# Two decoder layers on one core: the query latent's norm moved into the exponentials' scale, the cache latent's panels first, cache pages issued between the heads' weights

## The chip, the cores and the metric

The program runs on one core of a Trainium2 chip. It uses five engines: TensorE (matmuls; its weight loads are listed apart), VectorE, ScalarE, GpSimd and SyncE, whose queue here issues nearly all DMAs. The metric is the device time of one execution in microseconds (us), lower is better.

## The reference, cut to what matters

Two layers run over 512 prompt tokens and 64 sample tokens (8 sequences of 8), 576 columns in all. Layer 0 has multi-head latent attention between two feed-forward halves; layer 1 has an mLSTM in its place. The change touches the attention of layer 0 alone:

```python
z = h @ w_in                                    # 1024 -> 384 query, 256 cache, 32 rope columns
cq = rmsnorm(z[..., :Q_RANK], g_q)              # query latent
ckv = rmsnorm(z[..., Q_RANK:Q_RANK + KV_RANK], g_kv)   # cache latent, also an output
kr = rope(z[..., Q_RANK + KV_RANK:], pos)       # rope key, also an output
q = einsum('btr,rhd->bthd', cq, w_uq)           # 16 heads of 64 + 32
q_nope, q_rope = q[..., :64], rope(q[..., 64:], pos)
q_abs = einsum('...qhd,rhd->...qhr', q_nope, w_uk)
s = einsum(q_abs, ckv) + einsum(q_rope, kr)     # times MLA_SCALE, causal mask, softmax
o = einsum(softmax(s), ckv)                     # then w_uv and w_out
```

The sample tokens attend to 16 cached pages of 128 tokens each (per sequence, through a page table) and to their own new tokens. A norm divides each token's row by its root mean square, which is one factor per token; the scores of a token are linear in its query, so this factor can be applied to the query or to the scores.

## The kernel before

All activations are kept transposed: channels on the 128 partitions, the 576 tokens as columns. A weight panel is 128 output channels wide. Each panel is loaded into one of four slots of `raw`, split by ScalarE (`upper`, line 1572) and GpSimd (`lower`, line 1535) into a high and a low part in `whi` and `wlo` (two slots), and multiplied by `products` (line 1863): per chunk of 128 input channels six matmuls, high by high, high by low, low by high, each in two column spans. A panel with eight chunks is 48 matmuls. Results alternate between two PSUM places (`slot`). Semaphores count panels used (`panel_used`), results taken (`tile_taken`), parts ready (`whi_ready`, `wlo_ready`). The order on every engine is the order of the code.

Attention, layer 0 (`mla_loads`, `mla_lowers`, `mla_acts`, `mla_dves`, `mla_pes`):

- Six latent panels (`PM` to `PM + 5`): three of the query latent, two of the cache latent, one with the rope columns. VectorE scales each result by the token's norm `r` into `zc` (line 426) and adds up squares in `acc` (lines 432, 433). TensorE sums `acc` over the partitions by a matmul with ones (`sums`, line 1884), ScalarE takes the root (`root`, line 1578), VectorE the reciprocal (`rms`, line 1686). This is done for the layer's norm after panel 0, for the query latent after panel 3 (then `zc` is scaled, line 437, and split into `cqh` and `cql`, lines 328 and 442), and for the cache latent within panel 5 (then `ckv` is scaled, line 449).
- TensorE turns `ckv` and the rope key `krT` to token order in five tiles (line 632), VectorE copies them to `ckt` (lines 458, 459), from which they are stored as outputs and used for the samples.
- Heads in eight pairs (line 713 on TensorE): `turn_key_weights`, `query(h + 1)`, `scores` of both heads, `pair_values`, `absorbed` (sample queries into `QA`), `turn_probs(h)`, `query(h + 2)`, `turn_probs(h + 1)`, `keys(p + 1)`; `pair_outputs` of a pair opens the next. VectorE: `rope_query`, `row_maxima` of both heads, `normalise(h)`, copies, `normalise(h + 1)`, copies. ScalarE: `softmax_exp` of both heads (line 331).
- SyncE's queue (line 259 on): weights of heads 0 to 3; `w_uv`; then, when the rope key is ready, 16 rope pages and 12 cache pages of sample sequence 0, each with a register load of its page number; then the weights of heads 4 to 15 (line 275), each even head when TensorE has finished with the slot; then the output stores. GpSimd's queue issues the rope pages of sequences 1 to 7.
- The sample sequences follow, then the output projection.

Of the kernel before, what the change touches and what calls it, by code (L numbers as in the profile page):

```python
# [7 lines left out]
ACT = mybir.ActivationFunctionType  # L8
ALU = mybir.AluOpType
# [5 lines left out]
P = 128  # L15
# [9 lines left out]
NTT = 5  # L25
# [54 lines left out]
def hybrid_step(nc, ins, outs):  # L80
    I = ins
    with ExitStack() as ctx:
        def sem(name):
            return ctx.enter_context(nc.semaphore(name))
# [108 lines left out]
        ckt = mt.put("ckt", [P, NTT, KR + ROPE])  # L193
        PTs = mt.put("PTs", [P, 2, 512])
        krS = mt.put("krS", [P, TS])
        ptab = whole_ptab
        rl, gql = sA, ub
# [20 lines left out]
        zq_ready, cqh_act = sem("zq_ready"), sem("cqh_act")  # L218
# [7 lines left out]
        def rope_pages(q, b):  # L226

            for n in range(NPG):
                at = page(q, b, n)
                q.dma_start(rp[:, b % 2, n % 4, n // 4, :],  # L230
                            I["cache_krope"][0][bass.ds(at, 1), :, :].rearrange("a k r -> (a k) r")).then_inc(rpg[b % 2] if b else rope_first, 16)

        def mla_loads(sp, load):
            w = I["w_mla_in"][0].rearrange("(c p) n -> p c n", p=P)
            sp.dma_start(ptab[0:1, :], I["page_table"].rearrange("(a b) n -> a (b n)", a=1)).then_inc(wuv_ready, 16)
            for m in range(5):
                load(PM + m, 0, lambda d: [(d, w[:, :, m * P:(m + 1) * P], UNIT)])
            last = w[:, :, QR + KR - 64:QR + KR + ROPE]
            load(PM + 5, 0, lambda d: [(d[:, :, 0:96], last, 48),
                                       (d[:, :, 96:112], w[:, :, QR + KR + 16:QR + KR + 32], 32),  # L240
                                       (d[:, :, 112:128], w[:, :, QR + KR:QR + KR + 16], 32)])
            uq = I["w_uq"][0].rearrange("(c p) h d -> p c (h d)", p=P)
# [27 lines left out]
            sp.wait_ge(kr_ready, 1)  # L270
            sp.wait_ge(wuv_ready, 32)
            rope_pages(sp, 0)
            for g in range(3):
                page_group(0, g, 0)
            with sp.Fori(1, 4) as i:
                for k in range(4):
                    head(k, i)

            sp.wait_ge(ct_taken, 2 * NTT)
# [39 lines left out]
        def mla_acts(act, upper, root, square, norm):  # L319
            for k in range(6):  # L320
                upper(PM + 1 + k, 0, 8 if k < 5 else 3)
                if k == 0:
                    root(norm, D); norm += 1
                if k == 4:
                    root(norm, QR, rl); norm += 1
                    for c in range(3):
                        act.wait_ge(zq_ready, c + 1)
                        act.activation(cqh[:, c, :], zc[:, c, :], ACT.Copy).then_inc(cqh_act, 1)
            root(norm, KR, rl); norm += 1

            def softmax_exp(h):

                for n in range(4):
                    act.wait_ge(nm_ready, 4 * h + max(n + 1, 2))
                    act.activation(PP[:, h % 2, QT[n]:QT[n] + (n + 1) * P], score_banks(h % 2)[n], ACT.Exp,
                                   bias=st[:, h % 2, n:n + 1], accum_out=st[:, h % 2, 4 + n:5 + n]).then_inc(ex_ready, 1)
# [17 lines left out]
            upper(PH + 1, 0, 3)  # L354
            query_copy(0)
# [59 lines left out]
        def mla_dves(dve, v, link, rms, added):  # L415
# [7 lines left out]
            link(dve.tensor_scalar(gql[:, 0:3], gn[:, GCOL["q"]:GCOL["q"] + 3], SCALE, None, ALU.mult))  # L423
            for k in range(6):
                dve.wait_ge(panel_used, PM + k + 1)
                dve.tensor_tensor(zc[:, k, :], slot(t0 + k), r[:, :], ALU.mult).then_inc(tile_taken, 1)
                dve.wait_ge(tile_taken, t0 + k + 1)
                if k == 3:
                    rms(rl)
                    link(dve.memset(acc[:, 0:T], 0.0))  # L430
                if k < 5:
                    link(dve.tensor_tensor(sq[:, :], zc[:, k, :], zc[:, k, :], ALU.mult))
                    dve.tensor_tensor(acc[:, 0:T], acc[:, 0:T], sq[:, :], ALU.add).then_inc(acc_done, 1)
                    dve.wait_ge(acc_done, a0 + k + 1)
                if k == 3:
                    for c in range(3):
                        dve.scalar_tensor_tensor(out=zc[:, c, :], in0=zc[:, c, :], scalar=gql[:, c:c + 1], in1=rl[:, :],
                                                 op0=ALU.mult, op1=ALU.mult).then_inc(zq_ready, 1)
                if k == 4:
                    for c in range(3):  # L440
                        dve.wait_ge(cqh_act, c + 1)
                        dve.tensor_tensor(cql[:, c, :], zc[:, c, :], cqh[:, c, :].bitcast(F32), ALU.subtract).then_inc(cq_ready, 1)

            link(dve.tensor_tensor(sq[64:96, :], zc[96:128, 5, :], rope[96:128, :], ALU.mult))
            link(dve.tensor_tensor(krT[64:96, :], zc[64:96, 5, :], rope[64:96, :], ALU.mult))
            link(dve.tensor_tensor(krT[64:96, :], krT[64:96, :], sq[64:96, :], ALU.add))
            rms(rl)
            for c in range(2):
                dve.scalar_tensor_tensor(out=ckv[:, c, :], in0=zc[:, 3 + c, :], scalar=cols(GCOL["kv"] + c),
                                         in1=rl[:, :], op0=ALU.mult, op1=ALU.mult).then_inc(ckv_ready, 1)  # L450
# [3 lines left out]
            for j in range(NTT):  # L454
                n = P if j < 4 else TS
                dve.wait_ge(ct_ready, j + 1)
                b = 2 + j % 2
                dve.tensor_copy(ckt[0:n, j, 0:KR], ps[0:n, b, 0:KR]).then_inc(ct_taken, 1)
                dve.tensor_copy(ckt[0:n, j, KR:KR + ROPE], ps[0:n, b, KR + 64:KR + 96]).then_inc(ct_taken, 1)
            dve.wait_ge(ct_taken, 2 * NTT)  # L460
            dve.memset(st[:, 0, 0:1], 0.0).then_inc(ov_lo, 1)

            def rope_query(h):

                hh = h % 2
                dve.wait_ge(panel_used, PH + h + 1)
                link(dve.tensor_tensor(qtmp[64:96, :], slot(hh)[96:128, :], rope[96:128, :], ALU.mult))
                link(dve.tensor_tensor(Q[64:96, hh, :], slot(hh)[64:96, :], rope[64:96, :], ALU.mult))
                dve.tensor_tensor(Q[64:96, hh, :], Q[64:96, hh, :], qtmp[64:96, :], ALU.add).then_inc(qr_taken, 1)
                dve.wait_ge(qr_taken, h + 1)  # L470
                dst = QA[0:ROPE, 2, :].rearrange("p (t h) -> p t h", h=NH)[:, :, h:h + 1]
                link(dve.tensor_copy(dst, Q[64:96, hh, TP:T].rearrange("p (t a) -> p t a", a=1)))

            def row_maxima(h):

                for n in range(4):
                    dve.wait_ge(sc_ready, 4 * h + max(n + 1, 2))
                    dve.tensor_reduce(out=st[:, h % 2, n:n + 1], in_=score_banks(h % 2)[n], axis=AX.X, op=ALU.max,
                                      negate=True).then_inc(nm_ready, 1)
# [22 lines left out]
            for p in range(NH // 2):  # L502
# [13 lines left out]
                for hh in (0, 1):  # L516
                    dst = QA[:, 0:2, :].rearrange("p c (t h) -> p c t h", h=NH)[:, :, :, h + hh:h + hh + 1]
                    src = ps[:, 4, 256 + 128 * hh:384 + 128 * hh].rearrange("p (c t a) -> p c t a", c=2, a=1)
                    dve.tensor_copy(dst, src).then_inc(qa_taken, 1)
# [94 lines left out]
        def mla_pes(pe, v, products, sums, tiles, xgh, xgl):  # L614
            mm, tr = nc.tensor.matmul, nc.tensor.transpose
            hooks = {5: {6: lambda: sums(2)}}
            for k in range(6):
                pe.wait_ge(tile_taken, T0["mla_in"] + k - 1)
                products(PM + k, 0, 8, xgh, xgl, slot(T0["mla_in"] + k),
                         waits=(lambda n: pe.wait_ge(xg_ready, XG["mix0"] + n + 1)) if k == 0 else None, at=hooks.get(k))  # L620
                if k in (0, 3):
                    sums(8 if k == 0 else 3)
            pe.wait_ge(ckv_ready, 2)
            pe.wait_ge(tile_taken, T0["mla_in"] + 6)
            for j in range(NTT):
                n = P if j < 4 else TS
                b = 2 + j % 2
                if j >= 2:
                    pe.wait_ge(ct_taken, 2 * j - 2)
                for c in range(3):  # L630
                    src = ckv[:, c, j * P:j * P + n] if c < 2 else krT[:, j * P:j * P + n]
                    ins = tr(ps[0:n, b, c * P:(c + 1) * P], src, ident)
                ins.then_inc(ct_ready, 1)
            pe.wait_ge(ov_lo, 1)

            def query(h):

                products(PH + h, 0, 3, lambda n: cqh[:, n, :], lambda n: cql[:, n, :], slot(h % 2),
                         waits=(lambda n: pe.wait_ge(cq_ready, n + 1)) if h == 0 else None)
# [61 lines left out]
            def pair_outputs(p):  # L701
# [8 lines left out]
                ins.then_inc(pv_ready, 1)  # L710
            query(0)
            keys(0)
# [1360 lines left out]
```

## Time and profile before

| | us |
|---|---|
| median of 3 runs | 2667.47 (2667.03 to 2671.84) |
| the profiled execution's time | 2666.7 |
| its span, first to last instruction | 2664.9 |
| TensorE busy | 2585.9 |
| VectorE busy | 1390.8 |
| GpSimd busy | 919.5 |
| ScalarE busy | 647.5 |

The profile is of one execution. In its lines PE is TensorE, PEld its weight loads, DVE VectorE, ACT ScalarE, POOL GpSimd, SP SyncE (SPq its queue); L632 is line 632 of the kernel; times are in us from the span's start unless marked ns. The latent panels, the heads and the samples of layer 0 lie between about 446 and 880 us. The granted clock is that of TensorE as a share of 2.4 GHz.

### The profile page before, as it was taken

The numbers are of one execution on the slowest core, as the hardware profiler recorded it, in microseconds if no ns is written. First come the engines' busy times: TensorE is split into PE (matmuls) and PEld (weight loads), VectorE is DVE, ScalarE is ACT, GpSimd is POOL, SyncE is SP. The second block draws the span as 40 slices with busy tenths as digits, with TensorE's granted clock in tenths as the row PEclk, the third lists the DMA queues.
The fourth block names the chain that finished last, engine by engine and source line by source line (L and its number), as shares of the span: only waits on it lengthen the run. The fifth ranks groups of instructions, "written<-read, shape, count | busy, mean of one in ns | idle before, by whom it ended". The sixth has DMA issues, their size and how long they took to land.

```text
span 2664.9 us, 47391 instructions
## 1 busy us (share of the span) xinstructions
PE 2585.9 (97%) x18487; PEld 2441.4 (92%) x18487; DVE 1390.8 (52%) x1590; ACT 647.5 (24%) x995; POOL 919.5 (35%) x528
## 2 busy tenths in 40 slices
PE   7999999899899999999998999999999899999998
PEld 6999999677566999999998999999997799999998
DVE  5555424778344665553256555433334575554336
ACT  3222112244222122221123222212133222221122
POOL 2343334112330343433333434343322233343342
PEclk9999999899899999999999999999999999999998
DMA  4222223122332223222222222223323222222222
GB/s 132 87 79 86 71 85 89 52 39 56 89 100 75 64 79 87 79 80 77 87 82 87 79 87 80 75 82 92 97 58 99 84 81 86 84 82 73 85 86 70
DMA packets 411260, 215.71 MB, mean 81 GB/s; under 512 B 40597, under 2 KB 408346, under 8 KB 411162
## 3 DMA queue, kind: packets, MB, share of 16 engines
q1 hardware_dynamic: 405078, 209.04, 27.4%
q10 hardware_dynamic: 2500, 3.50, 0.4%
q0 software_dynamic: 3584, 1.84, 0.4%
q8 instruction: 64, 1.05, 0.2%
q14 instruction: 34, 0.28, 0.0%
HBM read 206.57 MB, written 7.76 MB: 80 GB/s over the span
## 4 chain that ended last, share of the span: by engine, by line
PE 93%; DVE 4%; issue 2%; SPq 1%; ACT 0%; POOL 0%; DMA 0%; DVEq 0%; POOLq 0%; ACTq 0%
PE ps L1881 26%; PE ps L1876 26%; PE ps L1878 26%; PE ps L791 2%; PE ps L825 2%; PE ps L666 1%; PE ps L744 1%; PE ps L1365 1%; PE ps L708 1%; PE ps L1377 1%; PE ps L697 1%; PE ps L675 0%; SPq L224 0%; PE ps L809 0%; PE ps L783 0%
## 5 line engine op out<-in xcount | busy, mean ns | idle before, releaser
L1538 POOL TENSOR_TENSOR wlo<-raw,whi 128x1024 fp32r<-128x1024 f32 (+3 forms) x383 | 830.5, 2169 | 1460.7 <-ACT whi L1576 1460.7
L1876 PE MATMUL ps<-xh,whi 128*128 128x320 f32 x3568 | 762.9, 294 | 10.2 <-DVE xl L1703 6.8
L1881 PE MATMUL ps<-xh,wlo 128*128 128x320 f32 x3568 | 761.9, 295 | 0.0
L1878 PE MATMUL ps<-xl,whi 128*128 128x320 f32 x3568 | 759.5, 294 | 0.0
L1576 ACT ACTIVATE whi<-raw 128x1024 fp32r<-128x1024 f32 (+3 forms) x383 | 366.0, 956 | 1495.0 <-PE ps L1881 1476.1
L1876 PEld LDWEIGHTS ps<-xh,whi 128*128 128x128 f32 x3568 | 547.3, 188 | 13.1 <-issue 4.8
L1881 PEld LDWEIGHTS ps<-xh,wlo 128*128 128x128 f32 x3568 | 546.4, 188 | 0.0
L1878 PEld LDWEIGHTS ps<-xl,whi 128*128 128x128 f32 x3568 | 542.7, 188 | 0.0
L1881 PE MATMUL ps<-uh,wlo 128*128 128x320 f32 (+1 forms) x1408 | 300.5, 294 | 0.0
L1878 PE MATMUL ps<-ul,whi 128*128 128x320 f32 (+1 forms) x1408 | 299.3, 294 | 0.0
L1876 PE MATMUL ps<-uh,whi 128*128 128x320 f32 (+1 forms) x1408 | 298.7, 293 | 0.0
L1742 DVE TENSOR_TENSOR sA<-sA,r 128x576 f32<-128x576 f32 x88 | 210.2, 2388 | 79.6 <-ACT sA L1593 79.6
L1751 DVE TENSOR_TENSOR ul<-ub,uh 128x576 f32 x88 | 224.4, 2550 | 12.5 <-DVE uh L1749 3.0
L1759 DVE SCALAR_TENSOR_TENSOR x<-ps,x 128x576 f32 x32 | 24.2, 758 | 383.9 <-PE ps L1881 383.9
L1876 PEld LDWEIGHTS ps<-uh,whi 128*128 128x128 f32 x1408 | 215.7, 188 | 0.0
L1881 PEld LDWEIGHTS ps<-uh,wlo 128*128 128x128 f32 x1408 | 215.4, 188 | 0.0
L1878 PEld LDWEIGHTS ps<-ul,whi 128*128 128x128 f32 x1408 | 213.4, 188 | 0.0
L1745 DVE TENSOR_TENSOR ub<-ps,sA 128x576 f32<-128x576 f32 x88 | 66.7, 758 | 188.8 <-PE ps L1881 188.7
L1740 DVE TENSOR_TENSOR tA<-ps,r 128x576 f32<-128x576 f32 x88 | 66.6, 757 | 164.2 <-PE ps L1881 163.3
L230 POOL DMA_DIRECT2D rp<-in_cache_krope x112 | 60.1, 536 | 100.9 <-issue 100.3
L1703 DVE SCALAR_TENSOR_TENSOR xl<-x,gn,xh (+1 forms) x56 | 82.1, 1475 | 6.1
L1710 DVE TENSOR_SCALAR xh<-x,gn x48 | 67.5, 1407 | 7.7 <-DVE x L1759 5.1
(329 smaller groups left out, 2317.0 us busy)
## 6 DMA issues: line engine op xcount, KB each, us to landing
raw<-in_w_ffa_in SPq DMA_DIRECT2D x88, 512.0 KB
raw<-in_w_ffb_in SPq DMA_DIRECT2D x88, 512.0 KB
pages<-in_cache_ckv SPq DMA_DIRECT2D x128, 128.0 KB, 2.1
raw<-in_w_ffa_out SPq DMA_DIRECT2D x32, 384.0 KB
raw<-in_w_ffb_out SPq DMA_DIRECT2D x32, 384.0 KB
raw<-in_w_mlstm_in SPq DMA_DIRECT2D x24, 512.0 KB
raw<-in_w_ffa_out SPq DMA_DIRECT2D x32, 320.0 KB
raw<-in_w_ffb_out SPq DMA_DIRECT2D x32, 320.0 KB
```

What stands on the lines that cost most here:

```text
L230: q.dma_start(rp[:, b % 2, n % 4, n // 4, :], I["cache_krope"][0][bass.ds(at, 1), :, :].rearrange("a k r -> (a k) r")).then_inc(rpg[b % 2] ...
L1538: pool.tensor_tensor(lo[:, 0:n, :], raw[:, p % RAW, 0:n, :], hi[:, 0:n, :].bitcast(F32), ALU.subtract).then_inc(wlo_ready, 1)
L1576: act.activation(hi[:, 0:n, :], raw[:, p % RAW, 0:n, :], ACT.Copy).then_inc(whi_ready, 1)
L1703: dve.scalar_tensor_tensor(out=lc, in0=xf, scalar=gn[:, bass.ds(c + GCOL[name], 1)], in1=hc.bitcast(F32), op0=ALU.mult, op1=ALU.subtract). ...
L1710: dve.tensor_scalar(hc, xf, gn[:, bass.ds(c + GCOL[name], 1)], None, ALU.mult).then_inc(chain, 1)
L1740: dve.tensor_tensor(tA[:, :], slot(ta), r[:, :], ALU.mult).then_inc(tile_taken, 1)
L1742: dve.tensor_tensor(sA[:, :], sA[:, :], r[:, :], ALU.mult).then_inc(chain, 1)
L1745: dve.tensor_tensor(ub[:, :], slot(ta + 1), sA[:, :], ALU.mult).then_inc(tile_taken, 1)
L1751: dve.tensor_tensor(lj, ub[:, :], hj.bitcast(F32), ALU.subtract).then_inc(u_ready, 1)
L1876: mm(out[:, t], hi[:, n, :], xh_n[:, t], start=first and n == 0, stop=False)
L1878: mm(out[:, t], hi[:, n, :], xl_n[:, t], start=False, stop=False)
L1881: ins = mm(out[:, t], lo[:, n, :], xh_n[:, t], start=False, stop=end)
```

## The change

- **Order of panels.** The two cache panels come first (`PM`, `PM + 1`), then the rope panel (`PM + 2`), then the three query panels. The cache latent's sums stand within the rope panel; its root, reciprocal and scaling follow beside the query panels.
- **Latent turns.** TensorE turns two token tiles after panel 4 and three after panel 5, in banks 6 and 7; ScalarE copies them to `ckt`, rope columns in the same copy.
- **Query norm.** The query latent isn't scaled by its norm any more. ScalarE writes `cqh` with the gain times `MLA_SCALE` as scale, VectorE `cql` in one operation, panel by panel. The sums of squares are taken by `latent_sums` within the first query, for the 64 sample tokens on all partitions (twice) and for the prompt tokens by token, 132 columns; their root and reciprocal are `rlq`. `rlq` scales the row maxima (one small product for two of them) and is the scale of the exponentials; for the samples it multiplies the absorbed queries and the rope rows in place of a copy. Each row maximum is now waited for by VectorE itself.
- **Main queue.** The weights of heads 4 and 5 come first; then follow 8 rope pages, heads 6 and 7, 8 rope pages, and four cache pages after each of the next three pairs' weights.

```diff
-        rl, gql = sA, ub
+        rlq = Region(nc, mt.at, whole.end).put("rlq", [P, 2 * TS + 4])
+        rl, gqs = sA, sd
...
-            for m in range(5):
-                load(PM + m, 0, lambda d: [(d, w[:, :, m * P:(m + 1) * P], UNIT)])
+            for m in (0, 1):
+                load(PM + m, 0, lambda d: [(d, w[:, :, (3 + m) * P:(4 + m) * P], UNIT)])
             last = w[:, :, QR + KR - 64:QR + KR + ROPE]
-            load(PM + 5, 0, lambda d: [(d[:, :, 0:96], last, 48),
+            load(PM + 2, 0, lambda d: [(d[:, :, 0:96], last, 48),
...
+            for m in range(3):
+                load(PM + 3 + m, 0, lambda d: [(d, w[:, :, m * P:(m + 1) * P], UNIT)])
...
-            sp.wait_ge(kr_ready, 1)
-            sp.wait_ge(wuv_ready, 32)
-            rope_pages(sp, 0)
-            for g in range(3):
-                page_group(0, g, 0)
-            with sp.Fori(1, 4) as i:
-                for k in range(4):
-                    head(k, i)
+            for p in range(2, NH // 2):
+                for k in (2 * p, 2 * p + 1):
+                    head(k % 4, k // 4)
+                if p == 2:
+                    sp.wait_ge(cq_ready, 3)
+                    sp.wait_ge(wuv_ready, 32)
+                    rope_pages(sp, 0, 0)
+                elif p == 3:
+                    rope_pages(sp, 0, 8)
+                elif p < 7:
+                    page_group(0, p - 4, 0)
...
+            def query_latent_upper(c):
+                act.wait_ge(tile_taken, T0["mla_in"] + 4 + c)
+                act.activation(cqh[:, c, :], zc[:, c, :], ACT.Copy, scale=gqs[:, c:c + 1]).then_inc(cqh_act, 1)
+
+            def latent_copy(j):
+                n = P if j < 4 else TS
+                act.wait_ge(ct_ready, j + 1)
+                act.activation(ckt[0:n, j, :], ps[0:n, 6 + j % 2, 0:KR + ROPE], ACT.Copy).then_inc(ct_taken, 1)
...
-                    act.wait_ge(nm_ready, 4 * h + max(n + 1, 2))
+                    act.wait_ge(nm_ready, 2 * h + n // 2 + 1)
                     act.activation(PP[:, h % 2, QT[n]:QT[n] + (n + 1) * P], score_banks(h % 2)[n], ACT.Exp,
-                                   bias=st[:, h % 2, n:n + 1], accum_out=st[:, h % 2, 4 + n:5 + n]).then_inc(ex_ready, 1)
+                                   scale=rlq[:, 2 * TS + n:2 * TS + n + 1], bias=st[:, h % 2, n:n + 1], accum_out=st[:, h % 2, 4 + n:5 + n]).then_inc(ex_ready, 1)
...
+            act.wait_ge(ss_ready, norm + 1)
+            act.activation(rlq[:, :], ps[:, 5, 0:2 * TS + 4], ACT.Sqrt, bias=eps[:, 0:1], scale=1.0 / QR).then_inc(sd_ready, 1)
...
+                z = zc[:, (k + 3) % 6, :]
...
+                if k != 2:
+                    link(dve.tensor_tensor(sq[:, :], z, z, ALU.mult))
+                    if k > 2:
+                        dve.wait_ge(cqh_act, k - 2)
+                        dve.scalar_tensor_tensor(out=cql[:, k - 3, :], in0=z, scalar=gqs[:, k - 3:k - 2],
+                                                 in1=cqh[:, k - 3, :].bitcast(F32), op0=ALU.mult,
+                                                 op1=ALU.subtract).then_inc(cq_ready, 1)
...
+            dve.wait_ge(ct_taken, NTT)
+            v["norm"] += 1
+            dve.wait_ge(sd_ready, v["norm"])
+            link(dve.reciprocal(rlq[:, :], rlq[:, :]))
...
-                link(dve.tensor_copy(dst, Q[64:96, hh, TP:T].rearrange("p (t a) -> p t a", a=1)))
+                link(dve.tensor_tensor(dst, Q[64:96, hh, TP:T].rearrange("p (t a) -> p t a", a=1),
+                                       rlq[64:96, 0:TS].rearrange("p (t a) -> p t a", a=1), ALU.mult))
...
-                    dve.tensor_reduce(out=st[:, h % 2, n:n + 1], in_=score_banks(h % 2)[n], axis=AX.X, op=ALU.max,
-                                      negate=True).then_inc(nm_ready, 1)
+                    link(dve.tensor_reduce(out=st[:, h % 2, n:n + 1], in_=score_banks(h % 2)[n], axis=AX.X, op=ALU.max,
+                                           negate=True))
+                    if n % 2:
+                        m = st[:, h % 2, n - 1:n + 1]
+                        dve.tensor_tensor(m, m, rlq[:, 2 * TS + n - 1:2 * TS + n + 1], ALU.mult).then_inc(nm_ready, 1)
...
-                    dve.tensor_copy(dst, src).then_inc(qa_taken, 1)
+                    dve.tensor_tensor(dst, src, rlq[:, 0:2 * TS].rearrange("p (c t a) -> p c t a", c=2, a=1),
+                                      ALU.mult).then_inc(qa_taken, 1)
...
-            hooks = {5: {6: lambda: sums(2)}}
+            hooks = {2: {6: lambda: sums(2)}}
...
-                if k in (0, 3):
-                    sums(8 if k == 0 else 3)
+                if k == 0:
+                    sums(8)
+                if k == 4:
+                    latent_turns((0, 1))
+            latent_turns((2, 3, 4))
+
+            def latent_sums():
+
+                v["norm"] += 1
+                v["acc"] += 3
+                pe.wait_ge(acc_done, v["acc"])
+                every = ones[:, 0:1].to_broadcast([P, P])
+                for c in range(2):
+                    mm(ps[:, 5, c * TS:(c + 1) * TS], every, acc[:, TP:T], start=True, stop=True)
+                for j in range(4):
+                    ins = mm(ps[:, 5, 2 * TS + j:2 * TS + j + 1], acc[:, j * P:(j + 1) * P], ones[:, 0:1], start=True, stop=True)
+                ins.then_inc(ss_ready, 1)
...
-                         waits=(lambda n: pe.wait_ge(cq_ready, n + 1)) if h == 0 else None)
+                         waits=(lambda n: pe.wait_ge(cq_ready, n + 1)) if h == 0 else None,
+                         at={2: latent_sums} if h == 0 else None)
```

## Rows read from the trace of the kernel before

**Rows 1.** The page's part 1: busy us (share of the span) and instructions per engine.
```profile
PE 2585.9 (97%) x18487; PEld 2441.4 (92%) x18487; DVE 1390.8 (52%) x1590; ACT 647.5 (24%) x995; POOL 919.5 (35%) x528
```

**Rows 2.** Waits of TensorE, 440 to 700 us: us in total, times, longest.
```profile
PE ps L632 <- DVE ckv L449: 9.3, 1, 9.3
PE ps L666 <- ACT Q L340: 2.3, 1, 2.3
...
PE ps L1890 <- DVE acc L433: 1.2, 1, 1.2
PE ps L697 <- DVE PP L488: 0.8, 1, 0.8
```

**Rows 3.** Stretches: length, busy (instructions) per engine, granted clock, DMA share, GB/s.
```profile
490.10:499.40 9.30, 0.01 (x1) 0.01 (x1) 9.06 (x8) 0.52 (x1) 0.99 (x1) 0.71 0.31 113
499.40:504.00 4.60, 3.89 (x15) 2.52 (x15) 3.55 (x14) 0.00 (x0) 0.00 (x0) 0.50 0.05 7
...
488.00:490.00 2.00, 2.00 (x15) 1.72 (x13) 1.25 (x2) 0.74 (x1) 0.00 (x0) 1.00 0.00 0
538.00:540.00 2.00, 2.00 (x6) 1.01 (x5) 1.18 (x3) 1.91 (x8) 0.00 (x0) 0.61 0.55 101
```

**Rows 4.** TensorE's timeline: start, duration, line, operation, operands, count, idle before.
```profile
461.00 0.53 PE L1876 MATMUL ps<-xh,whi 128*128 128x320 f32 x2 [0.72 <-DVE zc L426]
...
473.74 1.02 PE L1890 MATMUL ps<-acc,cf 128*128 128x512 f32 x2
...
508.17 1.88 PE L647 MATMUL ps<-ckv,raw 128*128 128x512 f32 x4
...
512.47 0.39 PE L666 MATMUL ps<-Kp,Q 96*128 96x128 f32 x2
...
529.47 0.44 PE L654 MATMUL ps<-cf,raw 128*128 128x128 f32 x2
...
553.17 0.44 PE L654 MATMUL ps<-cf,raw 128*128 128x128 f32 x2
...
564.09 1.31 PE L697 MATMUL ps<-cf,PP 128*128 128x128 f32 x10
...
572.83 0.44 PE L654 MATMUL ps<-cf,raw 128*128 128x128 f32 x2
```

**Rows 5.** VectorE's timeline, latent panels and the third pair of heads.
```profile
461.77 2.84 DVE L433 TENSOR_TENSOR acc<-acc,sq 128x576 f32<-128x576 f32 x1
...
466.24 0.76 DVE L433 TENSOR_TENSOR acc<-acc,sq 128x576 f32<-128x576 f32 x1
...
475.81 3.75 DVE L1690 RECIPROCAL sA<-sA 128x576 f32<-128x576 f32 x1 [1.04 <-ACT sA L1581]
...
558.63 3.39 DVE L478 TENSOR_REDUCE st<-ps 128x1 f32<-128x128 f32 x8
...
562.26 1.27 DVE L488 TENSOR_SCALAR PP<-PP,st 128x128 f32<-128x128 f32 x4
```

**Rows 6.** GpSimd's timeline, a lowering beside the latent panels.
```profile
461.52 2.48 POOL L1538 TENSOR_TENSOR wlo<-raw,whi 128x1024 fp32r<-128x1024 f32 x1 [3.38 <-ACT whi L1576]
```

**Rows 7.** The main queue's timeline of issues, first pages and head 4.
```profile
501.45 16.75 SPq L230 DMA_DIRECT2D rp<-in_cache_krope  x16
518.96 12.69 SPq L267 DMA_DIRECT2D pages<-in_cache_ckv  x12
531.99 1.58 SPq L1467 DMA_DIRECT2D raw<-in_w_uq  x3
```

**Rows 8.** ScalarE's timeline, high part of head 4's weights.
```profile
536.04 0.52 ACT L1576 ACTIVATE whi<-raw 128x384 fp32r<-128x384 f32 x1 [5.85 <-DMA raw<-in_w_uk]
```

**Rows 9.** VectorE's groups by form, 508 to 664 us: busy us, mean ns.
```profile
L478 DVE TENSOR_REDUCE st<-ps 128x1 f32<-128x512 f32 x16 | 11.0, 685 | 1.5 <-PE ps L667 1.4
...
L478 DVE TENSOR_REDUCE st<-ps 128x1 f32<-128x128 f32 x16 | 4.6, 286 | 1.9 <-PE ps L667 1.7
L485 DVE RECIPROCAL st<-st 128x4 f32<-128x4 f32 x16 | 2.6, 164 | 0.2
```

## What I expect of the change, and why

> **What bounds the kernel now.** The page's busy line comes first: TensorE is busy for 97% of the span [rows 1]. So only two things can move the end: TensorE's own work, and the few places where it waits or runs at the lower clock. Next I read whom TensorE waited for in the stretch that the diff touches, 440 to 700 us [rows 2]. The reader is to see one large wait, 9.3 us of the first latent transpose for `ckv`, one of 2.3 us in the second pair of heads, and others around 1 us. The stretch view tells what the large wait costs besides: the granted clock is 0.71 of 2.4 GHz in the wait and 0.50 (1.2 GHz) in the transposes behind it, while behind the 1.2 us wait near 486 us it is 1.00 [rows 3]. TensorE's timeline gives the marks that I count from [rows 4]: panel 2 of the latent projection starts at 461.00, the first scores at 512.47, the pairs' key-weight transposes at 529.47, 553.17 and 572.83.
>
> The order of the latent panels makes the large wait. The cache latent needs a norm of its own (sums, root, a reciprocal of 3.75 us [rows 5], two scalings), and it is finished last, so nothing is left for TensorE to do. The change computes it first, with three query panels behind it as cover.
>
> **Panels and latent, 461.00 to the first scores.** Before, 512.47 - 461.00 = 51.47 us [rows 4]. The new order, step by step:
> - Two panels took 473.74 - 461.00 = 12.74 us, so 6.3 each and 0.1 for a start after a wait; an eighth of a panel (one chunk) is 0.79; one set of norm sums is 1.0 [rows 4].
> - Panel 2 (rope) now holds the sums of the two cache panels ahead of its chunk 6, that is at 461.00 + 6 x 0.79 = 465.75. These need the second square sum, which VectorE ends at 466.24 + 0.76 = 467.0, late because the sum before it took 2.84 us instead of 0.76 beside GpSimd's lowering of 461.52 to 464.00 [rows 5, 6]. A new wait of 1.3 us. Then sums 1.0 and two chunks 1.65: 469.7.
> - Panels 3 and 4 end at 476.0 and 482.3. Beside them VectorE has to finish `ckv`: scaling of panel 2 to 470.5, three rope products of 0.75 (the second meets a lowering of about 470.9 to 473.4 and ends 0.6 behind it, as the sum at 461.77 did [rows 5, 6]) to 474.8, reciprocal 3.75 [rows 5] to 478.6, clearing and two scalings of 0.8 to 481.0. That is 1.3 us ahead of 482.3, so the latent's transposes do not wait. This is the cover; were it gone, each us late is a us of TensorE.
> - Two token tiles are turned behind panel 4: six transposes, at 1.31 us for ten [rows 4] 0.7 with the gap. Panel 5: 483.0 to 489.4. Three more tiles, where the last waits for a ScalarE copy of about 0.45 between: 490.7.
> - First query: chunks 0 and 1 to 492.3. Its third chunk stands behind the new sums by token, and these behind the last square sum. VectorE has scaling, square, `cql` and sum behind 489.4, four operations of 0.76 with a ScalarE copy to wait for: 492.5. The sums are two narrow matmuls and four of one column; no row shows them. The nearest is a set of norm sums, 1.0 [rows 4]; six weight loads instead of two make me take 1.25, with 0.7 and 2.4 as ends. Then 494.6 with chunk 2.
> - Keys, key weights and second query follow as before, from 508.17 to 512.47 there, 4.3 [rows 4]: 498.95.
>
> So 37.95 instead of 51.47: **13.5 us less**. Gone are 9.3 of wait, 1.2 and smaller ones, a set of sums and the half clock on transposes and first query; added are 1.3 and 0.2 of waits, 0.6 between the transposes, and 1.25. The root of the query's norm (ScalarE, 132 columns) and its reciprocal (132 of 576 columns at 3.75 us: 0.9) run beside chunk 2 and the keys. `rope_query(0)` starts about 1 us behind the query's end; most of that falls into idle VectorE time ahead of `rope_query(1)`, and I charge 0.2.
>
> **The main queue.** Before, 16 rope pages and 12 cache pages are issued in one row from 501.45 to 531.65, and the weights of head 4 only from 531.99 [rows 7]. ScalarE waits 5.85 us for them [rows 8], TensorE 2.3 [rows 2], and the clock falls to 0.61 [rows 3]. The second pair takes 553.17 - 529.47 = 23.70, the next, undisturbed one 572.83 - 553.17 = 19.66 [rows 4]. After the change heads 4 and 5 go out as soon as the second query is done, near 499, and the pages follow in lots of 8 or 4. One page costs 12.69 / 12 = 1.06 us of the queue [rows 7], so a lot is 8.5 at most; seven weight issues are about 4: 12.5 of 19.65 us, and the next weights are still issued on time. `w_uv` is now issued at 489.4 and needed by TensorE near 504; before, the queue passed its arrival with the first page at 501.45 [rows 7] from an issue 0.7 later. **4.05 us less.** All page lots are out before the samples begin.
>
> **The heads' loop.** Per pair VectorE now waits for each of eight row maxima and adds four products of two columns; the exponentials get a scale from memory; three copies become products of the same shapes (no charge: their shapes are those of the copies). Is VectorE's part covered? In the pair at 556, the maxima start at 558.63 and take 3.39 together [rows 5]; single ones take 0.286 to 0.685 in four widths [rows 9], the two between 0.41 and 0.55: 1.93 per head, 3.86 per pair, so they overlap by 0.07 each. `normalise` ends at 562.26 + 1.27 = 563.53 and TensorE takes its result at 564.09 [rows 4, 5]: the cover is 0.56, some 0.5 net of the handover. With waits each maximum costs its duration and a gap of 0.035 (as between other waited-for operations of this stretch). The small product is unseen; a reciprocal of four columns takes 0.164 [rows 9] and I take 0.15, overlapping its follower by 0.07; ends 0.06 and 0.28. Two heads: 2 x (1.93 + 4 x 0.035 + 2 x 0.08) = 4.46, that is 1.05 more (0.7 to 1.6). TensorE so waits **0.55 us in each of eight pairs** (0.2 to 1.1), a wait that was not there; in the last pair the whole 1.05 counts, as VectorE is already late there (0.8) [rows 2]. Sum: 7 x 0.55 + 1.05 = 4.9 us more. The first head's exponentials, started later by the paired maxima, still end some 0.6 us before VectorE asks for them, even at 0.1 more each for the scale.
>
> **Sum.** 13.5 + 4.05 - 0.2 - 4.9 = 12.4 us off the profiled execution's 2666.7 (span 2664.9): 2654.3. The median of the runs is 0.8 above that execution: **2655**.
>
> **Rivals.**
> 1. The pairs don't wait: the small products are short and hide within the 0.56 of cover. For: 0.7 at the low end is near it. Against: the eight waits alone cost 8 x 0.105 = 0.84. Gain 17.3, time 2650.
> 2. Ports. VectorE's sum of two operands from SBUF was held by a running lowering to 0.6 us behind its end [rows 5, 6]. In the first pair the rope row of the samples' queries becomes such an operation, due at 498.1, and the lowering for head 2 is due at 498.15: if it is second it loses 1.5, and the second scores wait 1.4. The same at the latent's scaling could put 1 us on panel 5, and longer small products 0.3 on each pair. Together 4.5 to 5 us: 2659.5. The Trainium skill, SBUF — State Buffer, section Who interferes with whom, has a rule that speaks against this change: a VectorE instruction with two SBUF inputs and a GpSimd one that reads SBUF exclude each other, and the later one waits in full. By that rule a product in place of a copy can cost a whole lowering where I charged nothing; the trace agrees (2.84 for 0.76).
> 3. The head weights still come late, behind pages: the 4.05 stays. Against it: 7 us of slack per pair. Time 2659.
> 4. Slower than before: each pair's new wait also lowers the clock. In the second pair the 2.3 us wait was followed by a stretch at 0.61 and cost 4.05 - 2.3 = 1.75 more [rows 2, 3, 4]. Eight times 1.75 is 14: 2669; if it stays low as long as behind the 9.3 us wait, twice that, 28: 2683. It decides from 12.4 / 8 = 1.55 us of lost clock per pair. Against it: the 1.2 us wait near 486 was followed by 1.00 [rows 3].
>
> **How the numbers follow.** Forecast 0.6 (own range 2653 to 2657.5), rival 1 0.16, rival 2 0.14, rival 3 0.05, rival 4 0.05. The range of 8 in 10 spans rivals 1 and 2 and the bounds of the small products and sums: 2650 to 2661. A difference of 0.2% (5.3 us) is about what a measurement of this kernel can tell from none. Forecast and rivals 1 to 3 are faster by more, up to 0.03 in the tail of rivals 2 and 3; rival 4 is split between same (0.02) and slower: faster 0.92, same 0.05, slower 0.03.
>
> **What would show it.** Right: no wait for `ckv` at the transposes; clock 1.00 from panel 2 to the last pair; a wait of about 1.3 us for the square sum inside panel 2; the first scores near 499; no ScalarE wait for `w_uk`; a pair's period of 20.2 instead of 19.65, with TensorE waiting for `normalise`. Wrong: a wait for `ckv` or for the latent copies, a period of 19.7 or above 21, a granted clock below 1 in the loop, or a wait for weights of heads 4 to 15.

## The result, and the profile after

| | before | after |
|---|---|---|
| median us (11 runs each) | 2667.03 (2664.23 to 2671.84) | 2660.20 (2658.67 to 2661.75) |
| ratio, 95% interval | | 0.9974 [0.9966, 0.9981] |
| span of the profiled execution | 2664.9 | 2658.7 |

The change is faster by 0.26%. It was forecast at 2655, so it brought 6.8 us of some 12. The time lies within the wide range, near its upper end, and outside the forecast's own range of 2653 to 2657.5.

The busy line of the page after, beside [rows 1]:

```profile
PE 2586.4 (97%) x18495; PEld 2443.5 (92%) x18495; DVE 1391.6 (52%) x1609; ACT 655.8 (25%) x1000; POOL 919.8 (35%) x528
```

TensorE's busy time has hardly changed (2585.9 before), so the gain must lie in its waits. The waits of TensorE from 440 to 700 us (us in total, times, longest), beside [rows 2]:

```profile
PE ps L733 <- DVE PP L508: 8.0, 9, 3.7
...
PE ps L744 <- DVE PT L515: 1.2, 1, 1.2
PE ps L1929 <- DVE acc L458: 1.1, 1, 1.1
PE ps L783 <- DVE KT L550: 0.9, 1, 0.9
```

The 9.3 us for `ckv` and the 2.3 us behind the pages are gone. At the top stands a wait that before came to 0.8 us once: the turn of the probabilities waits for `normalise` (L508) nine times, eight times about 0.54 and once 3.7. TensorE's timeline places them (start, duration, line, operation, operands, count, idle before), beside [rows 4]:

```profile
461.80 0.54 PE L1915 MATMUL ps<-xh,whi 128*128 128x320 f32 x2 [0.72 <-DVE zc L449]
...
467.85 1.12 PE L1929 MATMUL ps<-acc,cf 128*128 128x512 f32 x2 [1.05 <-DVE acc L458]
...
483.20 0.38 PE L646 MATMUL ps<-cf,ckv 128*128 128x128 f32 x2
...
490.66 0.38 PE L646 MATMUL ps<-cf,ckv 128*128 128x128 f32 x2
...
494.15 0.66 PE L666 MATMUL ps<-acc,cf 128*128 128x64 f32 x4
...
500.69 0.38 PE L702 MATMUL ps<-Kp,Q 96*128 96x128 f32 x2
...
518.30 0.44 PE L690 MATMUL ps<-cf,raw 128*128 128x128 f32 x2
...
639.87 0.44 PE L690 MATMUL ps<-cf,raw 128*128 128x128 f32 x2
...
651.40 1.31 PE L733 MATMUL ps<-cf,PP 128*128 128x128 f32 x10 [0.54 <-DVE PP L508]
...
656.42 2.39 PE L733 MATMUL ps<-cf,PP 128*128 128x128 f32 x10 [3.71 <-DVE PP L508]
660.02 4.53 PE L744 MATMUL ps<-PT,Vp 128*64 128x512 f32 x16 [1.21 <-DVE PT L515]
...
665.97 1.11 PE L795 MATMUL ps<-cf,rp 128*128 128x128 f32 x4 [1.41 <-DVE oTl L520]
```

Panel 2 to the first scores is 500.69 - 461.80 = 38.89 us (51.47 before). From the second to the last key-weight transpose it is 639.87 - 518.30 = 121.57, six pairs of 20.26 (23.70 once and 19.65 five times before). The last pair holds the 3.71. VectorE's timeline shows what it did then:

```profile
455.55 3.75 DVE L1729 RECIPROCAL r<-r 128x576 f32<-128x576 f32 x1 [2.34 <-ACT r L1620]
...
462.57 2.84 DVE L458 TENSOR_TENSOR acc<-acc,sq 128x576 f32<-128x576 f32 x1
...
472.46 2.86 DVE L462 TENSOR_TENSOR krT<-zc,cf 32x576 f32<-32x576 f32 x1
...
480.65 1.55 DVE L467 SCALAR_TENSOR_TENSOR ckv<-zc,gn,sA 128x576 f32<-128x576 f32 x2
...
499.66 0.26 DVE L488 TENSOR_TENSOR QA<-Q,rlq 32x64 f32<-32x64 f32 x1
...
503.55 0.75 DVE L495 TENSOR_REDUCE st<-ps 128x1 f32<-128x128 f32 x2
504.33 0.16 DVE L499 TENSOR_TENSOR st<-st,rlq 128x2 f32<-128x2 f32 x1
504.41 1.27 DVE L495 TENSOR_REDUCE st<-ps 128x1 f32<-128x384 f32 x2
...
652.51 3.85 DVE L508 TENSOR_SCALAR PP<-PP,st 128x128 f32<-128x128 f32 x4
...
932.19 3.75 DVE L1729 RECIPROCAL r<-r 128x576 f32<-128x576 f32 x1 [2.16 <-ACT r L1620]
```

The last `normalise` takes 3.85 us where all others take 1.27. Beside it GpSimd lowers the first weight panel of the output projection, a step of the kernel that the diff does not touch (GpSimd's timeline after, with two earlier lowerings):

```profile
472.01 2.70 POOL L1577 TENSOR_TENSOR wlo<-raw,whi 128x1024 fp32r<-128x1024 f32 x1 [7.21 <-ACT whi L1615]
...
500.00 1.01 POOL L1577 TENSOR_TENSOR wlo<-raw,whi 128x384 fp32r<-128x384 f32 x1 [5.05 <-ACT whi L1615]
...
653.39 2.35 POOL L1577 TENSOR_TENSOR wlo<-raw,whi 128x1024 fp32r<-128x1024 f32 x1
```

It ends at 655.74 and `normalise` at 656.36. `normalise` is four instructions; the view of the tile `PP` from 655 to 656 us lists the last two (durations in ns, then first and last start):

```profile
L508 DVE TENSOR_SCALAR PP<-PP,st x2: 474/1734/2995, 653.0 to 655.9; 128x384 f32<-128x384 f32 x1, 128x512 f32<-128x512 f32 x1
```

The third, of 384 columns, takes 2.995 us where it takes 0.415 in the other pairs, and is over only behind the lowering; the fourth follows it. That is the pattern of the square sum in [rows 5, 6], which was held by its lowering too. The timelines of VectorE and GpSimd in the kernel before show how near this was:

```profile
663.09 1.27 DVE L488 TENSOR_SCALAR PP<-PP,st 128x128 f32<-128x128 f32 x4
...
664.95 2.36 POOL L1538 TENSOR_TENSOR wlo<-raw,whi 128x1024 fp32r<-128x1024 f32 x1
```

`normalise` ended at 664.36, 0.59 ahead of the lowering. The lowering starts 13.5 us behind the last pair's key-weight transpose in both kernels (651.40 before); `normalise` starts 11.69 behind it before and 12.64 after. VectorE came 0.95 later, and so the end of `normalise` met the lowering.

The stretches after (length, busy time and instructions of PE, PEld, DVE, ACT, POOL, granted clock, DMA share, GB/s), beside [rows 3]:

```profile
462.00:500.00 38.00, 36.85 (x260) 33.80 (x260) 30.93 (x35) 10.67 (x19) 9.99 (x6) 1.00 0.20 51
...
520.00:650.00 130.00, 126.75 (x807) 93.98 (x806) 106.78 (x258) 65.14 (x162) 18.82 (x25) 1.00 0.25 57
...
656.00:660.00 4.00, 2.39 (x10) 2.00 (x11) 2.32 (x5) 0.60 (x1) 0.00 (x0) 0.50 0.00 0
660.00:664.00 4.00, 3.98 (x14) 1.74 (x16) 0.00 (x0) 0.00 (x0) 0.00 (x0) 0.50 0.00 0
664.00:668.00 4.00, 2.59 (x16) 2.19 (x13) 2.68 (x4) 0.60 (x1) 0.00 (x0) 0.50 0.20 47
```

Full clock in the panels and in the loop, and 1.2 GHz for the 12 us behind the long wait. In the kernel before the same place ran at 1.00, and the clock fell later, in the first sample (0.87, 0.50 and 0.77 in the three stretches of 4 us from 672 to 684). So part of what the last pair loses comes back: from its key-weight transpose to the samples' turned rope rows (L795) it is 26.10 us against 19.32, but up to the first sample's last maximum 42.40 against 38.64, that is only 3.76 more.

The account: panels and latent -12.58, first scores to second pair +0.61, second pair -3.44, five more pairs 5 x 0.61 = +3.05, last pair and first sample +3.76. Sum -8.6. From the layer norm's reciprocal ahead of all this (L1729) to the next norm's behind it, it is 932.19 - 455.55 = 476.64 us against 485.06, -8.4. The rest of the difference in span, +2.2, lies ahead of and behind this stretch, in code that is the same in both: 0.8 ahead of 455.55 and 1.4 behind. It is within the scatter of that code: in the profiles of this study's ten kernels, which all share it, it takes from 2179.2 us to 2183.4 (2179.8 before, 2182.1 after).

### The profile page after: what moved, and what is told of

Same layout as the page of the kernel before. It is cut to its first block, busy times and chain, and to the rows that moved or that the text cites. A ratio compares the mean times of both kernels' runs of the same rounds, so it can differ in the third digit from the quotient of the medians.

```text
span 2658.7 us, 47367 instructions
## 1 busy us (share of the span) xinstructions
PE 2586.4 (97%) x18495; PEld 2443.5 (92%) x18495; DVE 1391.6 (52%) x1609; ACT 655.8 (25%) x1000; POOL 919.8 (35%) x528
## 3 DMA queue, kind: packets, MB, share of 16 engines
q8 instruction: 64, 1.05, 0.2%
## 4 chain that ended last, share of the span: by engine, by line
PE 92%; DVE 6%; issue 1%; ACT 0%; DMA 0%; ACTq 0%; DVEq 0%
PE ps L1920 26%; PE ps L1915 26%; PE ps L1917 26%; PE ps L830 2%; PE ps L864 2%; DVE st L495 1%; PE ps L783 1%; PE ps L744 1%; PE ps L733 1%; PE ps L1404 1%; PE ps L1416 1%; DVE PP L508 1%; PE ps L683 1%; PE ps L848 0%; PE ps L822 0%
```

## The experiments

**The queue's order alone, in the kernel before.**

```diff
...
-            rope_pages(sp, 0)
-            for g in range(3):
-                page_group(0, g, 0)
-            with sp.Fori(1, 4) as i:
-                for k in range(4):
-                    head(k, i)
+            for p in range(2, NH // 2):
+                for k in (2 * p, 2 * p + 1):
+                    head(k % 4, k // 4)
+                if p == 2:
...
+                    rope_pages(sp, 0, 0)
+                elif p == 3:
+                    rope_pages(sp, 0, 8)
+                elif p < 7:
+                    page_group(0, p - 4, 0)
```

> The kernel before, with the main queue's new order alone: weights of heads 4 and 5 first, pages in lots behind the weights of later pairs. Queue theory: ScalarE's wait of 5.85 us for head 4 and TensorE's 2.3 us wait vanish, the second pair takes 19.65 instead of 23.70 us, time 4 us lower, about 2663. Rival (the wait in the second pair moves to another pair, or the pages now delay the samples): time 2666 to 2668, with a new wait on a DMA.

Measured: 2662.01 us (12 runs; 2667.97 for the kernel before beside it), ratio 0.9977 [0.9969, 0.9986]. TensorE's timeline has the second and third pair's key-weight transposes 19.65 apart:

```profile
530.72 0.44 PE L657 MATMUL ps<-cf,raw 128*128 128x128 f32 x2
...
550.37 0.44 PE L657 MATMUL ps<-cf,raw 128*128 128x128 f32 x2
```

The 4.05 us of the second pair are had in full by the order of the queue, and no later pair pays for the pages. Between the reciprocals it is 479.63 us, 5.43 less than before. Some 1.5 of that lie behind the heads, from the samples' turned rope rows to the next norm; that part takes from 265.8 to 269.3 in the ten profiles, with the old queue and with the new, so these 1.5 are not put down to the queue. After the change the second pair shows -3.44, because it also has the new 0.6 of every pair.

**VectorE's new steps on the maxima alone, in the kernel before.** Each maximum is waited for, and two at a time are multiplied by ones; the exponentials wait for the pair of maxima. Order of panels and queue stay, and so do the three copies.

```diff
...
-                    dve.tensor_reduce(out=st[:, h % 2, n:n + 1], in_=score_banks(h % 2)[n], axis=AX.X, op=ALU.max,
-                                      negate=True).then_inc(nm_ready, 1)
+                    link(dve.tensor_reduce(out=st[:, h % 2, n:n + 1], in_=score_banks(h % 2)[n], axis=AX.X, op=ALU.max,
+                                           negate=True))
+                    if n % 2:
+                        m = st[:, h % 2, n - 1:n + 1]
+                        dve.tensor_tensor(m, m, ones[:, n - 1:n + 1], ALU.mult).then_inc(nm_ready, 1)
```

> The kernel before, with the row maxima of the changed one alone: VectorE waits for each maximum and multiplies two of them at a time, here by ones. Theory: TensorE waits 0.5 to 0.6 us for normalise in each pair but the second (there it waits for weights anyway), 7 x 0.58 = 4 us, and in the last pair normalise comes 0.95 us later and runs into the lowering of the first output panel, as in the changed kernel, 3.8 us; sum about 7.5 us, 2674.5. Rival (without the collision): the last pair costs 1 us, sum 4.5 to 5, 2672. Rival (the maxima cost nothing by themselves): 2667.

Measured: 2675.11 us (6 runs), ratio 1.0031 [1.0019, 1.0043]: 7.1 us slower than the kernel before. A row of TensorE's waits, and the last `normalise` and the lowering in the timelines of VectorE and GpSimd:

```profile
PE ps L700 <- DVE PP L491: 7.3, 8, 3.7
```

```profile
666.90 3.89 DVE L491 TENSOR_SCALAR PP<-PP,st 128x128 f32<-128x128 f32 x4
...
667.82 2.35 POOL L1541 TENSOR_TENSOR wlo<-raw,whi 128x1024 fp32r<-128x1024 f32 x1
```

These few short instructions make a wait of 0.50 in every pair but the second, where TensorE waits for weights, and the collision in the last one, with neither the new panel order nor the new queue. The collision has the price that it has after the change (3.89 for 1.27 here, 3.85 there).

**The lowering later, in the changed kernel.** GpSimd waits for the last `normalise` before it lowers the panel.

```diff
             rope_pages(pool, 1)
+            pool.wait_ge(pp_ready, 4 * NH)
             lower(PO, 0, 8)
```

> The changed kernel, with one wait added on GpSimd: the lowering of the first output panel starts only when the last head's normalise is done. Collision theory (the last normalise took 3.85 us instead of 1.27 because that lowering was running): normalise is back at 1.27, TensorE's longest wait in the last pair falls from 3.7 to about 1.2 us, the stretch at half clock behind it gets shorter, and the time falls by 2.5 to 3 us, to about 2657.5. Rival (VectorE is simply late by the added work, the lowering beside it is innocent): normalise stays long or the wait stays near 3.7, time 2660.

Measured: 2656.86 us (6 runs), ratio 0.9958 [0.9946, 0.9970]. The last `normalise` in VectorE's timeline and the turn behind it in TensorE's:

```profile
651.37 1.27 DVE L509 TENSOR_SCALAR PP<-PP,st 128x128 f32<-128x128 f32 x4
```

```profile
652.70 2.40 PE L734 MATMUL ps<-cf,PP 128*128 128x128 f32 x10 [1.13 <-DVE PP L509]
```

1.27 again, and a wait of 1.13 in place of 3.71, 2.6 less. So the lowering is the cause of the long `normalise`. The turn now starts 652.70 - 638.73 = 13.97 us behind the last pair's key-weight transpose, where before it was 664.41 - 651.40 = 13.01: 0.96 later, which is the forecast's 1.05. Between the norms' reciprocals the gain over the changed kernel is 476.64 - 474.49 = 2.15. The clock still fell around the wait of 1.13 (0.57 and 0.50 in the two stretches of 2 us from 652 to 656), which the forecast did not have.

**Fewer waits, in the changed kernel.** VectorE waits once for two maxima.

```diff
-                    link(dve.tensor_reduce(out=st[:, h % 2, n:n + 1], in_=score_banks(h % 2)[n], axis=AX.X, op=ALU.max,
-                                           negate=True))
+                    dve.tensor_reduce(out=st[:, h % 2, n:n + 1], in_=score_banks(h % 2)[n], axis=AX.X, op=ALU.max,
+                                      negate=True).then_inc(chain, 1)
+                    v["chain"] += 1
                     if n % 2:
+                        dve.wait_ge(chain, v["chain"])
                         m = st[:, h % 2, n - 1:n + 1]
```

> The changed kernel with one wait for two maxima instead of one for each; the samples' rope row stays ahead of the maxima. In the trace of light_both two maxima with one wait take 0.62 instead of 0.75 us: 4 x 0.13 = 0.5 us less per pair against 0.54 us of wait. Theory: the pair's period falls from 20.26 to 19.65 to 19.75, so the single waits are nearly all of the pairs' loss and the small products themselves fit into the cover that was there. Rival (the small products and the rope row's product carry the loss): period stays above 20. The last pair still collides with the lowering.

One run gave 2653.32 us (2668.16 for the kernel before beside it); a single run has no interval, so the reading rests on the trace. VectorE's timeline in the third pair:

```profile
541.94 0.62 DVE L495 TENSOR_REDUCE st<-ps 128x1 f32<-128x128 f32 x2
542.60 0.16 DVE L501 TENSOR_TENSOR st<-st,rlq 128x2 f32<-128x2 f32 x1
```

Two maxima take 0.62 instead of 0.75 (and 1.15 instead of 1.27); four such groups in a pair give 0.5 back. The pair's period is 19.75. The last `normalise` ended at 648.59, 0.14 ahead of the lowering at 648.73: the collision, which was expected to stay, is gone too, without a wait on GpSimd.

**The same with the samples' rope row behind `normalise`.** For the second head of a pair the product `QA<-Q,rlq` (L488) moves from ahead of the maxima to behind `normalise(h + 1)`.

```diff
...
                 normalise(h + 1)
+                rope_row(h + 1)
                 turned_copies(h)
```

> The changed kernel, with two steps off VectorE's path in the pair: one wait for two maxima instead of one for each, and the samples' rope row behind normalise instead of ahead of the maxima. Worked out: 4 x 0.1 + 0.29 = 0.7 us less per pair, more than the 0.54 us that TensorE waits. Theory (the pairs' wait is VectorE's added work): no wait for normalise in pairs 1 to 7, period 19.65 instead of 20.26, 4.3 us less; in the last pair normalise ends 0.3 us ahead of the lowering, another 2.7 less: 2653. If the last pair still collides: 2656. Rival (the wait is set by the exponentials' longer instructions with two operands from memory): period stays above 20, time 2659 to 2660.

Measured: 2653.36 us (6 runs), ratio 0.9947 [0.9935, 0.9959]. The period is 19.65, with no wait inside the pairs. But in the last pair the rope row now meets the lowering; the timelines of VectorE, GpSimd and TensorE:

```profile
649.86 2.80 DVE L492 TENSOR_TENSOR QA<-Q,rlq 32x64 f32<-32x64 f32 x1
...
650.18 2.36 POOL L1586 TENSOR_TENSOR wlo<-raw,whi 128x1024 fp32r<-128x1024 f32 x1
...
654.80 4.54 PE L753 MATMUL ps<-PT,Vp 128*64 128x512 f32 x16 [3.60 <-DVE PT L521]
```

2.80 us for an operation of 0.26, and TensorE waits 3.60 for the copies behind it. The moved row takes 0.1 off each pair, and the last pair loses that again to the same collision with another instruction: between the reciprocals it is 469.96 us, and 469.75 for the kernel with fewer waits. So the expected 2653 was met by luck: it was worked out with no collision left.

**Both, and the lowering behind the last copies.**

```diff
             rope_pages(pool, 1)
+            pool.wait_ge(tr_dve, 2 * NH)
             lower(PO, 0, 8)
```

> As light_both, and the lowering of the first output panel waits for the last pair's turned copies. In light_both the lowering met the samples' rope row of the last head instead of normalise and TensorE waited 3.6 us for the turned copies. Theory: that wait falls to about 1.2 us as in the kernel before, time 2.5 us below light_both, about 2651. Rival (the rope row is late for another reason): 2653.

Measured: 2650.77 us (5 runs), ratio 0.9936 [0.9922, 0.9949]. TensorE's timeline in the last pair, and the stretch of its outputs (columns as above):

```profile
636.82 0.44 PE L700 MATMUL ps<-cf,raw 128*128 128x128 f32 x2
...
656.37 0.66 PE L805 MATMUL ps<-cf,rp 128*128 128x128 f32 x4 [1.42 <-DVE oTl L527]
```

```profile
652.00:656.00 4.00, 2.37 (x16) 1.26 (x16) 0.81 (x2) 0.60 (x2) 2.35 (x1) 1.00 0.00 0
```

The last pair takes 19.55 (19.32 before, 26.10 after the change), at full clock. Between the reciprocals it is 468.91 us, 16.2 less than before. This kernel has the lead and the queue of the change without its price in the loop: the forecast's first two terms are 13.5 + 4.05 = 17.55.

**The cache latent's sums one panel later.** On top of the last kernel the sums stand at the start of panel 3 instead of within panel 2.

```diff
-            hooks = {2: {6: lambda: sums(2)}}
+            hooks = {3: {0: lambda: sums(2)}}
```

> As light_later, and the sums of the two cache panels stand ahead of panel 3 instead of within panel 2, by when the second square sum is long done. Theory: the new wait of 1.05 us goes and nothing takes its place, since the rope panel's result is then ready earlier for VectorE: first scores 37.85 instead of 38.9 us behind the start of panel 2, time about 2650. Rival (the cache latent gets ready too late for its transposes): a wait for ckv of 0.5 us or more at the latent turns, time as light_later or above.

Measured: 2647.62 us (5 runs), ratio 0.9924 [0.9911, 0.9938]. TensorE's timeline:

```profile
460.86 0.53 PE L1925 MATMUL ps<-xh,whi 128*128 128x320 f32 x2 [0.72 <-DVE zc L450]
...
467.30 1.02 PE L1939 MATMUL ps<-acc,cf 128*128 128x512 f32 x2
...
498.43 0.38 PE L712 MATMUL ps<-Kp,Q 96*128 96x128 f32 x2
```

The sums no longer wait; panel 2 to the first scores is 37.57, 1.32 less than after the change, and `ckv` is ready 4.2 us ahead of its turns (1.0 after the change). This is the lowest median of the study. Its interval overlaps that of the kernel before it in this list, and its median is 3.15 lower, more than the 1.32 explains.

**And the values' copy behind the last `normalise`.** In the last pair alone the copy of the values (L534 after the change) moves behind the second `normalise`.

```diff
...
+                if p == NH // 2 - 1:
+                    values_copy(p)
                 rope_row(h + 1)
```

> As light_hook, and in the last pair alone the copy of the values stands behind the second normalise instead of ahead of it, where TensorE has nothing else to do than wait. Theory: the last pair's wait for normalise, 1.0 us in light_both, falls by 0.6, time about 2649.5; if this keeps the clock from falling, 1 to 2 us less. Rival (the copy is late for the last pair's outputs): same as light_hook.

Measured: 2649.50 us (5 runs), ratio 0.9931 [0.9917, 0.9945], which is not to be told from the kernel without it. TensorE's wait for `normalise` fell from 0.94 to 0.78, where 0.6 less was expected, and the one for the turned copies rose from 1.21 to 1.66: the cost moved by one step. In its profile the clock stayed at 1.00 through the last pair, and between the reciprocals it is 466.05 us against 467.48; the medians do not show this.

## Why the prediction was right in part, and where it missed

**The lead (-13.5, measured -12.58).** The mechanism held: no wait for `ckv` (ready at 482.2, panel 4 done at 483.2, a cover of 1.0 where 1.3 was worked out), a wait of 1.05 for the square sum inside panel 2 (1.3), clock 1.00. The terms of 0.9 that were missed are small ones, all on the low side. The turns between panels cost 484.23 - 483.20 = 1.03 behind panel 4, where 0.7 was taken, and 1.6 behind panel 5 instead of 1.3; the sums by token 1.36 instead of 1.25, behind a wait of about 0.2, as forecast. For the charge of 0.2 for `rope_query(0)` TensorE shows no wait. The collision that the forecast did charge came as charged: the second rope product took 2.86 instead of 0.75 and ended 0.61 behind its lowering (472.46 + 2.86 = 475.32, 472.01 + 2.70 = 474.71).

**The queue (-4.05).** Right in mechanism and size: the run with the queue alone has exactly 19.65 for the second pair. Rival 3 is out.

**The wait in the pairs (0.55 in each).** Measured 0.54, and 0.61 in the period (20.26; 20.2 was forecast). The small product takes 0.16 (0.15 was taken from the reciprocal of four columns). Rival 1 did not happen, but the kernel with fewer waits, the moved rope row and the later lowering has pairs without a wait, as it described, and takes 2650.77 against its 2650.

**The last pair (+1.05, measured +3.76): the step that failed.** The prediction charged "the whole 1.05", as VectorE was already late there, and asked only who waits for VectorE. It did not ask what else stands at that place on the other engines. The lateness itself was sized well (0.95). But `normalise` had 0.59 us to the lowering on GpSimd, so being late by 0.95 brought its end into the lowering and cost 2.6 more; the runs with the later lowering and with VectorE's steps alone show this from both sides. The longer wait also brought the lower clock at 656 to 668, part of which is balanced by full clock from 672 to 684, in the first sample, where the kernel before fell to 0.50.

**Rival 2 (2659.5)** had the mechanism and nearly the time, but not the place. Neither of its places cost anything. The scalings of the latent took 1.55 for two. The first pair's rope row took 0.26, but it ended at 499.92, only 0.08 ahead of the lowering that starts at 500.00: that was luck. A third place did cost, with an instruction that the change does not alter. The Trainium skill, SBUF — State Buffer, section Who interferes with whom, counts `tensor_scalar` among the operations that can take the port pair shared with GpSimd, and says that whichever side issues first gets the pair for its whole instruction while the other fully blocks. The traces agree that one of the two is held for about the length of the other (2.995 us for 0.415 of a `tensor_scalar` of `normalise`, 2.80 for 0.26 of a product of two operands from SBUF, beside lowerings of 2.35). They do not agree on the order, as far as records of starts can tell it: both held instructions started by their records ahead of the lowering, by 0.4 and 0.32. Here the measurement decides: a start ahead of the lowering was no safety.

**Rival 4 (the clock in each pair)** is out: 1.00 from 520 to 650 with a wait of 0.54 in each pair. At the end of the loop, with waits of 3.71 and 1.21 behind each other, the clock did fall.

What remains is 2.2 us between the account and the span, outside the changed code and within the scatter of that code; one profile of each kernel cannot place it. The lead was not run by itself either: its size is read from the traces, and the kernel with the later lowering and lighter maxima bears it out only together with the queue.

## What to carry to other kernels

When a change makes an engine later by some tenths of a microsecond, look at each place where it is last and list what the other engines do there in the same two microseconds. A wait on the critical path can be sized from the engine's own rows; a collision between two engines cannot. Its price here was about the other instruction's length (some 2.6 us for a lowering of 2.35), and the margin to it is to be read in the trace before. Short instructions on an engine with 0.5 us of cover are best counted with their waits: here eight waits and four products of 0.16 in each pair cost 7.1 us where they stood alone, the collision that they caused included, and one wait for two maxima gave each pair back 0.51 of the 0.61 us that the change had cost it.

## What was not expected of the hardware

- An instruction held by a lowering ended shortly behind it: 0.61 for a square sum and a rope product of 576 columns each, about 0.2 for the `tensor_scalar` of 384 columns, 0.12 for the rope row of the lighter kernel. Starting first by the record did not help: the `tensor_scalar` started 0.4 ahead of its lowering, the rope row 0.32. Two operations that were over 0.08 and 0.14 ahead of a lowering (the first pair's rope row, `normalise` with fewer waits) kept their usual length.
- The clock behind two short waits is not the same from profile to profile. With waits of 1.02 and 1.21 around the last turn it stayed at 1.00 (the kernel of 2650.77 us), and with 0.78 and 1.66 too (2649.50). With 1.12 and 1.21 it fell (the kernel with fewer waits, 0.50 from 652 to 654), and with 0.94 and 1.21, in the profile of the kernel with the lowest median:

```profile
650.00:652.00 2.00, 2.00 (x8) 0.68 (x6) 0.00 (x0) 0.00 (x0) 1.28 (x1) 0.50 0.00 0
```

The outputs of the last pair (L754) took 3.93 us there and 2.37 at full clock. What decides between the two was not tried, and as each kernel was profiled once, it may be the single execution and not the kernel.
